# One of four token blocks of a PEER layer by gathered expert rows, three dense

### What does this kernel compute?

```python
def peer_layer(h, w_query, peer_keys1, peer_keys2, peer_u, peer_v):
    ...
    q = (hf @ w_query).reshape(t, PEER_HEADS, D_KEY)               # 8 heads
    s1 = jnp.einsum('thd,hnd->thn', q[..., :D_HALF], peer_keys1)   # 128 keys
    s2 = jnp.einsum('thd,hnd->thn', q[..., D_HALF:], peer_keys2)
    v1, i1 = lax.top_k(s1, PEER_TOPK)                              # 16
    v2, i2 = lax.top_k(s2, PEER_TOPK)
    ...
    sc, ci = lax.top_k(cand, PEER_TOPK)       # best 16 of the 16 x 16 sums
    ...
    idx = e1 * N_KEYS + e2                    # 8 x 16 = 128 of 16384 experts
    gates = jax.nn.softmax(sc, axis=-1)
    ...
        u = peer_u[ix]                        # rows of 1024
        a = jax.nn.gelu(jnp.einsum('td,thkd->thk', hx, u), approximate=False)
        vsel = peer_v[ix]
        return jnp.einsum('thk,thkd->td', gx * a, vsel)
```

### What does the change do?

The first block of 128 tokens no longer goes through the dense products. Its 128 expert numbers per token stay as an index (`index`), GpSimd gathers one row of `peer_u` and `peer_v` together (`expert_rows`, 2,048 floats) for each of the 128 tokens and each of the 128 picks, VectorE takes the dot with the token (`dot`) and, after gelu and gate on ScalarE (`weigh`), adds the value row (`add_value`) into two PSUM banks. The other three blocks stay dense: up matmuls have 384 columns, and down matmuls are token-major, one per block and half of the width (three blocks, two halves, three parts). In the down stage ScalarE makes the high parts of the weights in halves and GpSimd the low parts only. At the end the sums are copied out of PSUM and turned back by TensorE. Routing steps are spread among the one-hots in another way. The core of the diff:

```diff
-EARLY = (14, 12, 12, 10)
+EARLY = (18, 8, 8)
 TURNING = 2
-EXPS = (11, 5, 5, 5)
-AMONG = (16, 16, 16, 16)
+EXPS = (14, 0, 0)
+AMONG = (32, 32, 16)
+DENSE = (1, 2, 3)
+NEXT = (2, 3, 0)
+AHEAD = (0, 0, 90)
+DN = P * len(DENSE)
+ROWS = 9
...
+        ROW_PLANES = (48, 52, 56, 0, 4, 8, 12, 40, 44)
...
+            unsplit("w_query", lambda k: pe.wait_ge(shifted_ready, KC + k + 1), lambda k: plane(TMPH + k))
+            for k in range(KC):
+                last = nc.tensor.transpose(ps[:, 4 + k // 4, k % 4 * P:k % 4 * P + P], A[:, TMPH + k, 0:P], ident[:])
+            last.then_inc(tokens_ready, 1)
+            linear("w_query", "norm2", begun=True)
...
-                begun, last = three(ps[:, p % 2, :], (wh, wl), (hi("norm2", k), lo("norm2", k)), k == 0, k == KC - 1)
+                begun, last = three(ps[:, p % 2, 0:DN], (wh, wl), (hi("norm2", k)[:, dense], lo("norm2", k)[:, dense]),
+                                    k == 0, k == KC - 1)
...
-                    for d in range(8):
-                        begun, last = three(ps[:, d, :], (wh[:, d, :], wl[:, d, :]), (hi("mixed", s), lo("mixed", s)),
-                                            n == 0, n == NKEY - 1)
-                        if d == 0:
-                            begun.then_inc(tiles_started, 1)
+                    for b, bank in enumerate(DOWN_BANKS):
+                        for half in range(2):
+                            d = slice(4 * half, 4 * half + 4)
+                            begun, last = three(ps[:, bank + half, :],
+                                                tuple(part("mixed", s)[:, b * P:(b + 1) * P] for part in (hi, lo)),
+                                                tuple(w[:, d, :].rearrange("p b t -> p (b t)") for w in (wh, wl)),
+                                                n == 0, n == NKEY - 1)
+                            if b == 0 and half == 0:
+                                begun.then_inc(tiles_started, 1)
...
+            def turn_sums(j, b):
+
+                rows = A[:, SUM_PLANES[b]:SUM_PLANES[b] + 2, :].rearrange("p a t -> p (a t)")
+                return nc.tensor.transpose(ps[:, TURNED_BANKS[j], b * P:(b + 1) * P], rows[:, j * P:(j + 1) * P], ident[:])
+
+            pe.wait_ge(acc_taken, TB - 1)
+            for j in range(2):
+                for b in range(TB - 1):
+                    turn_sums(j, b)
+            pe.wait_ge(acc_taken, TB)
+            for j in range(2):
+                turn_sums(j, TB - 1).then_inc(out_turned, 1)
+            for j in range(2, KC):
+                for b in range(TB):
+                    last = turn_sums(j, b)
+                last.then_inc(out_turned, 1)
+            pe.wait_ge(residual_ready, RES["peer"] + 2)
...
+            def high_weights(n):
+
+                act.wait_ge(weights_loaded[n % RING], 16 * (n // RING + 1))
+                act.wait_ge(tiles_started, n - SPLIT + 2)
+                for half, ready in ((0, half_ready), (1, whi_ready)):
+                    b = slice(4 * half, 4 * half + 4)
+                    fn(whi[n % SPLIT][:, b, :], ring[n % RING][:, b, :], ACT.Copy).then_inc(ready, 1)
+
+            def weigh(n):
+
+                act.wait_ge(dots_ready, n + 1)
+                fn(shares[:, n:n + 1], dots[:, n:n + 1], ACT.Gelu).then_inc(gelu_ready, 1)
+                act.wait_ge(gelu_ready, n + 1)
+                fn(shares[:, n:n + 1], shares[:, n:n + 1], ACT.Copy, scale=gates[:, n:n + 1]).then_inc(share_ready, 1)
 
...
+            for m in range(NKEY):
+                if m + 2 < NKEY:
+                    high_weights(FIRST["down"] + m + 2)
+                if m + 4 < NKEY:
+                    high_mixed(m + 4)
+                if m == POS_AT:
+                    act.wait_ge(route_ready, 4)
+                    act.dma_start(plane(POS).bitcast(I32), positions).then_inc(pos_loaded, 16)
+                if m == SIN_AT:
+                    act.wait_ge(rope_in, 1)
+                    fn(plane(SIN), plane(SIN), ACT.Sin)
+                    fn(plane(COS), plane(COS), ACT.Sin).then_inc(rope_out, 1)
+                if m >= 1:
+                    weigh(m - 1)
+            weigh(P - 1)
+            for b in range(TB):
+                if b == 0:
+                    act.wait_ge(row_used, P)
+                else:
+                    act.wait_ge(sums_ready, b)
+                bank = DOWN_BANKS[b - 1] if b else 2
+                fn(A[:, SUM_PLANES[b]:SUM_PLANES[b] + 2, :], ps[:, bank:bank + 2, :], ACT.Copy).then_inc(acc_taken, 1)
...
+            def one_hot(tb, tok):
+
+                dve.wait_ge(onehot_free, tb * P + tok + 1)
+                t = slice(tok, tok + 1)
+                v.tensor_scalar(hot2[:, tok % 4, :], grid, turned[:, 1, t], None, ALU.is_equal)
+                v.tensor_scalar(hot1[:, tok % 4, :], grid, turned[:, 0, t], turned[:, 2, t], ALU.is_equal,
+                                ALU.mult).then_inc(onehot_ready, 1)
+
+            def mix(n):
+
+                dve.wait_ge(ring_loaded[n % 8], 16 * (n // 8 + 1))
+                dve.wait_ge(gates_loaded[n // 4 % 2], 16 * (n // 8 + 1))
+                a = A[:, UR + n % 8, 0:DN].rearrange("p (b t) -> p b t", b=len(DENSE))
+                v.tensor_tensor(a, a, gate_ring[:, n // 4 % 2, :, n % 4 * P:n % 4 * P + P], ALU.mult)                    .then_inc(mixed_ready, 1)
+
+            def low_mixed(n):
+
+                dve.wait_ge(mixed_hi, n + 1)
+                v.tensor_tensor(lo("mixed", n % 4)[:, 0:DN], A[:, UR + n % 8, 0:DN],
+                                hi("mixed", n % 4)[:, 0:DN].bitcast(F32), ALU.subtract).then_inc(mixed_lo, 1)
+
+            def dot(n):
+
+                dve.wait_ge(rows_loaded[n % ROWS], 16 * (n // ROWS + 1))
+                u = row_buffer(n)[:, 0:D]
+                v.scalar_tensor_tensor(out=u, in0=u, scalar=1.0, in1=tokens, op0=ALU.mult, op1=ALU.mult,
+                                       accum_out=dots[:, n:n + 1]).then_inc(dots_ready, 1)
+
+            def add_value(n):
+
+                dve.wait_ge(share_ready, n + 1)
+                values = row_buffer(n)[:, D:2 * D].rearrange("p (a t) -> p a t", a=2)
+                by = shares[:, n:n + 1]
+                if n == 0:
+                    ins = v.tensor_scalar(row_sums, values, by, None, ALU.mult)
+                else:
+                    dve.wait_ge(row_used, n)
+                    ins = v.scalar_tensor_tensor(out=row_sums, in0=values, scalar=by, in1=row_sums, op0=ALU.mult,
+                                                 op1=ALU.add)
+                ins.then_inc(row_used, 1)
+
...
+            for i in range(ROUTE_STEPS):
+                route_step(DENSE[0], i)
+            for tb in range(len(DENSE)):
+                step = AHEAD[tb]
+                for i in range(step):
+                    route_step(NEXT[tb], i)
                 dve.wait_ge(route_taken, tb + 1)
-                if tb + 1 < TB:
-                    taken("keys", 8 + tb * 2 + 3)
                 for tok in range(P):
...
-            mix(0)
-            with dve.Fori(0, NKEY // 8 - 1) as i:
-                for n in range(8):
-                    mix(n + 1, i)
-                    low_mixed(n, i)
-            for n in range(NKEY - 8, NKEY):
-                if n + 1 < NKEY:
-                    mix(n + 1)
-                low_mixed(n)
+                    one_hot(tb, tok)
+                    until = AHEAD[tb] + (EXPED - AHEAD[tb]) * (tok + 1) // P
+                    while step < until:
+                        route_step(NEXT[tb], step)
+                        step += 1
+                for i in range(EXPED, ROUTE_STEPS):
+                    route_step(NEXT[tb], i)
+            for n in range(4):
+                mix(n)
+                if n:
+                    low_mixed(n - 1)
+            mix(4)
+            low_mixed(3)
+            dve.wait_ge(tokens_taken, 1)
+            for m in range(NKEY):
+                dot(m)
+                if m >= 2:
+                    add_value(m - 2)
+                if m + 4 < NKEY:
+                    low_mixed(m + 4)
+                if m + 5 < NKEY:
+                    mix(m + 5)
+                if m == ROPE_AT:
+                    rope_angles()
+            for n in range(P - 2, P):
+                add_value(n)
             for j in range(KC):
-                dve.wait_ge(sums_ready, j + 1)
-                v.scalar_tensor_tensor(out=X[:, j, :], in0=ps[:, j, :], scalar=ada_col(GATE2, j), in1=X[:, j, :],
-                                       op0=ALU.mult, op1=ALU.add).then_inc(residual_ready, 1)
+                dve.wait_ge(out_turned, j + 1)
+                v.scalar_tensor_tensor(out=X[:, j, :], in0=ps[:, TURNED_BANKS[j], :], scalar=ada_col(GATE2, j),
+                                       in1=X[:, j, :], op0=ALU.mult, op1=ALU.add).then_inc(residual_ready, 1)
 
...
+            def low_weights(n):
+
+                raw, h, rest = ring[n % RING], whi[n % SPLIT], wlo[n % SPLIT]
+                pool.wait_ge(half_ready, n - FIRST["down"] - 1)
```

(207 more changed lines are left out.)

107 lines of the change are left out of this document (56 added, 51 removed).

### Where does the old version spend its time?

One profiled execution on the slowest core, in us unless ns is written; L12 is line 12 of the kernel. 1 busy time (PEld: TensorE's weight loads), 2 busy tenths in 40 slices (PEclk: granted clock), 3 DMA queues, 4 the chain that ended last, 5 costly groups with the idle time before them and its releaser, 6 DMA issues. The chain is left out here.

```text
span 3378.9 us, 44826 instructions
## 1 busy us (share of the span) xinstructions
PE 3274.0 (97%) x15420; PEld 2658.8 (79%) x15420; DVE 1952.9 (58%) x3122; ACT 796.6 (24%) x1357; POOL 1936.7 (57%) x1152
## 2 busy tenths in 40 slices
PE   6999999999999999999999998999999999899998
PEld 5767888888888878888888766788877888688886
DVE  8762659485885557777777344423236788533225
ACT  2232222121222111111111243322124554222103
POOL 5435654646455566666666432466656665366674
PEclk9999999999999999999999999999999999999999
DMA  7322333636353575555555210222222111122232
GB/s 288 150 75 81 118 126 117 228 109 235 111 221 121 181 260 198 190 198 189 188 189 197 75 57 32 81 96 96 100 87 87 63 63 51 63 93 98 95 106 75
DMA packets 141178, 438.30 MB, mean 130 GB/s; under 512 B 13600, under 2 KB 13728, under 8 KB 136864
## 3 DMA queue, kind: packets, MB, share of 16 engines
q1 hardware_dynamic: 82544, 301.62, 25.3%
q10 hardware_dynamic: 58544, 135.55, 11.4%
HBM read 367.91 MB, written 69.21 MB: 129 GB/s over the span
## 5 line engine op out<-in xcount | busy, mean ns | idle before, releaser
L2279 POOL TENSOR_SCALAR whi<-ring 128x1024 fp32r<-128x1024 f32 x510 | 555.2, 1089 | 1384.6 <-issue 665.4
L2281 POOL TENSOR_TENSOR wlo<-ring,whi 128x1024 fp32r<-128x1024 f32 x510 | 1300.0, 2549 | 42.6
L443 PE MATMUL ps<-norm_hi,whi 128*128 128x512 f32 x1288 | 551.1, 428 | 2.7 <-POOL wlo L2281 1.5
L445 PE MATMUL ps<-norm_hi,wlo 128*128 128x512 f32 x1288 | 505.2, 392 | 0.0
L444 PE MATMUL ps<-norm_lo,whi 128*128 128x512 f32 x1288 | 503.6, 391 | 0.0
L443 PE MATMUL ps<-mixed_hi,whi 128*128 128x512 f32 x1024 | 399.1, 390 | 2.7 <-DVE mixed_lo L1958 2.7
L444 PE MATMUL ps<-mixed_lo,whi 128*128 128x512 f32 x1024 | 399.1, 390 | 0.0
L445 PE MATMUL ps<-mixed_hi,wlo 128*128 128x512 f32 x1024 | 398.9, 390 | 0.0
L1954 DVE TENSOR_TENSOR A<-A 128x512 f32<-128x512 f32 x128 | 353.9, 2765 | 20.8 <-DMA A<-gate_map 20.0
L443 PE MATMUL ps<-mix_hi,whi 128*128 128x512 f32 x744 | 290.7, 391 | 0.0
L445 PE MATMUL ps<-mix_hi,wlo 128*128 128x512 f32 x744 | 289.4, 389 | 0.0
(11 more groups left out here) (350 smaller groups left out, 5283.6 us busy)
## 6 DMA issues: line engine op xcount, KB each, us to landing
ring<-stream SPq DMA_DIRECT2D x519, 512.0 KB, 3.2
gelu_map<-A ACTq DMA_DIRECT2D x128, 256.0 KB, 2.1
gate_map<-A ACTq DMA_DIRECT2D x16, 2048.0 KB, 11.9
A<-gelu_map ACTq DMA_DIRECT2D x128, 256.0 KB, 3.1
A<-gate_map ACTq DMA_DIRECT2D x32, 1024.0 KB, 6.4
A<-ada_w SPq DMA_DIRECT2D x10, 2048.0 KB, 7.9
A<-ada_w SPq DMA_DIRECT2D x4, 1024.0 KB, 23.4
X<-x_in SPq DMA_DIRECT2D x1, 2048.0 KB, 20.0
```

The source lines that it names most:

```text
L443: first = mm(out_, lh, rh, start=start, stop=False)
L445: return first, mm(out_, ll, rh, start=False, stop=stop)
L2279: g.tensor_scalar(h[:], raw[:], 1.0, 0.0, ALU.mult, ALU.add).then_inc(whi_ready, 1)
L2281: g.tensor_tensor(rest[:], raw[:], h[:].bitcast(F32), ALU.subtract).then_inc(split_ready, 1)
```

### How fast was the old version?

| | before |
|---|---|
| median of 3 runs | 3380.03 us |
| span of the profiled execution | 3378.9 us |
| TensorE busy | 3274.0 us (97%) |
| VectorE busy | 1952.9 us (58%) |
| GpSimd busy | 1936.7 us (57%) |
| ScalarE busy | 796.6 us (24%) |
| mean DMA rate over the span | 130 GB/s |

### What was expected?

TensorE was to bound the up stage; queue traffic and VectorE's waits behind GpSimd the down stage. From 3380 us, 170 less up, 60 more down and 15 more for the ends gave 3285 us, range 3210 to 3390.

### Did it help?

Run time went down by 5.2%.

The changed kernel takes 3204.24 us (median of 4 runs, 3200.54 to 3210.18), 0.9483 of the time before (95% interval 0.9467 to 0.9499): 176 us less.

The account below looks back on a forecast made before the run.

Parts of the forecast that it names:

- the right sign: Whole kernel: forecast to get faster, chance 0.82; within 0.2% had 0.03 and slower 0.15.
- forecast 170 us less: Up stage: matmuls of 384 instead of 512 columns and fewer one-hots save 160 plus 30 us, less 20 us of stall.
- scaled to 4.15: Up stage: matmuls shrunk from 512 to 384 columns scale to about 0.17 us each, 4.1 to 4.2 us a tile.
- had allowed 20: Up stage: 20 us of stall, for the third block's one-hot pairs coming eight to a tile with routing between them.
- forecast 60 us more: Down stage: 5.5 to 6.5 us a tile, likeliest 5.9, against 5.43 before, despite TensorE needing only 4.07 us.
- 15 us for the ends: Down stage's added work: token rows, evictions and turning the sums back cost about 15 us.
- the floor of 5.5 us for the queues: Down stage: about 1.95 MB a tile at q1's rate of about 353 GB/s takes 5.5 us.
- the 0.4 us above it: Down stage: the likeliest tile time was put at 5.9 us, above the queues' 5.5 us.
- VectorE's own work: Down stage: 1,024-wide dot and add take 1.5 us each at most, from a 0.75 us row for 512 elements.
- VectorE waits behind GpSimd: Down stage: operations with two SBUF operands wait for GpSimd, whose subtraction takes 2.7 us and which also issues each gather.
- The other side of the forecast: Down stage: GpSimd and VectorE nearly always exclude one another, or gather issue is dear: 7.2 us a tile, kernel about 3450 us.

### Why the forecast had the right sign and half of the size

**The main cause.** TensorE set the pace of both stages before, and the change takes a quarter of the columns from its up matmuls, a quarter of the one-hot products and a quarter of its down matmuls (18 instead of 24 a tile). Of the 176 us, 146 come from the up stage (824 to 678 us), where TensorE still sets the pace and so nearly all of the saving counts. Only 31 us come from the down stage (702 to 671 us): there TensorE could go at 4.06 us a tile instead of 5.43, which would be 175 us, but 5.08 us is the pace because of what the gathered block asks of the queues, VectorE and GpSimd.

**Up stage, forecast 170 us less: right mechanism, a little too much.** Where no one-hots come between, ScalarE's gelus follow one another every 4.3 us or so, where the forecast had scaled to 4.15, about 20 us over 128 tiles. TensorE was idle for 31 of 678 us (2 of 824 before), where the forecast had allowed 20: 16 us of it waiting for VectorE's one-hots and 12 us for ScalarE's gelus, which themselves waited for stores of gelu outputs (57 us in all).

**Down stage, forecast 60 us more and 15 us for the ends: here the forecast failed.** It was to take 5.9 us a tile, above the 5.43 of before, and takes 5.08; 0.8 us over 128 tiles is the 105 us by which this term is off. The up stage, 24 us short of its forecast, hides part of that in the sum. The step that failed is the floor of 5.5 us for the queues. Two parts of the term were mis-sized, and one was right:

- The queues. The forecast divided 1.95 MB a tile by 353 GB/s, the weight queue's bytes over its share of busy time, and got 5.5 us as a floor. The queues can do 410 GB/s in this mix: with VectorE's dot cut to an eighth, and also with the order of ScalarE and VectorE changed alone, they ran at 408 to 410 GB/s and then set 4.76 to 4.84 us a tile. So the floor was 0.7 us a tile too high, and the 0.4 us above it were judged, not added up. A mean over the whole span was taken for a ceiling. The Trainium skill, "DMA: Bandwidth & Descriptors", section "Where 436 GB/s comes from", puts the ceiling of the sixteen ports at about 435 GB/s; the windows of 100 us in these runs reach at most 413 GB/s, near it and not above. The same section of the Trainium skill has the HBM side bind transfers between HBM and SBUF at about 358 GB/s; these runs, of one core, do not bear that out, with 404 to 413 GB/s over hundreds of us. The kernel before showed as much for a moment, at the end of its up stage (last number of the row, GB/s):

```profile
1180.00:1190.00 10.00, 10.00 (x46) 8.29 (x45) 0.00 (x0) 1.19 (x2) 6.26 (x4) 1.00 1.04 411
```

- VectorE's own work. Dot and add of 1,024 elements were given up to 1.5 us each; undisturbed they took 1.21 and 1.28 us.
- VectorE waits behind GpSimd: right, and shown. With GpSimd's subtractions cut to 8 of 128 columns, VectorE's mix fell from 1.39 to 0.55 us and its low part from 1.33 to 0.57 us, at unchanged work, and the kernel took 3167.46 us. The Trainium skill, "SBUF — State Buffer", section "SBUF: two separate sides", says that an operation of VectorE with two SBUF inputs and one of GpSimd that reads SBUF exclude one another for the whole instruction. The traces agree: the mix ended 0.41 us after GpSimd's half did, and the add, with one operand in PSUM, kept 1.28 us in every run.

**What sets 5.08 us.** Three limits lie close together, and a ring of waits on top of them. TensorE allows 4.06 us (half of the gathered bytes and short subtractions together: 3071.74 us). VectorE and GpSimd, holding each other up, allow 4.35 us (half of the gathered bytes alone: 3122.78 us, 81 us less than the changed kernel; VectorE without idle time, only its mix held up). For that 4.35 us a rival stands untested: in the same run ScalarE's weight part mostly waited until TensorE began a tile, GpSimd's halves followed it, and TensorE's next tile began 0.13 us after these, a round of 4.37 us as well; shorter subtractions relieve both. The queues allow about 4.8 us.

The changed kernel is above all three, because ScalarE's list chains VectorE's mix to the next weight tile: mix, mixed high part, weight high part, GpSimd's halves, and behind these the next low part and mix, 4.4 to 6.5 us a turn (from the end of one mix to the end of the next) in the trace and 5.08 on average. Taking the mixed high part and the low part behind it one turn later, with all bytes and operations kept, opened that ring and gave 3175.37 us, 29 us less, and then the queues were the limit. Why one turn in four takes 6.5 us is open; ScalarE issues a load of the gate map (0.74 us) as often, but no run took that out.

How the stage falls into the ring is a reading of the traces, not shown by a run of its own. The changed kernel has two stretches of 4.37 us a tile (1072 to 1098 and 1172 to 1221 us of the span). Each ends in a wait of VectorE for a load of the gate map, 3.9 and 6.4 us, and behind the second the kernel stays in the slow rhythm, even where no operation waits for a transfer any more. With half of the bytes it returns to the fast one after the start. That fits the 81 us, more than the 29 us that opening the ring alone gave.

**The other side of the forecast**, 7.2 us a tile if GpSimd and VectorE exclude one another through nearly all of their work, did not come: a gather kept GpSimd for 1.1 to 1.2 us on average (1.8 us at most), a dot begun 0.19 us into one still took its 1.21 us, and GpSimd was busy for 521 of 671 us.

### What carries over to other kernels?

A relief of the engine that sets the pace is worth what the next limit leaves of it, so price that limit stage by stage, and take a queue's ceiling from the fastest stretch of a trace and not from bytes over the busy share of the whole. Where several engines stand near 100%, look for a ring: follow what each one's wait ended on until the first comes round again, and time several turns, as they need not be alike. If their mean is longer than every engine's own list, a buffer of distance in one engine's order can buy time without any work saved, as the 29 us here.

### What did the runs show that had not been expected?

An operation of VectorE can be held up by two of GpSimd's in a row: in the changed kernel a low part of 384 columns that takes 0.55 us alone took 2.69 us, from 1503.84 to 1506.53, across both halves of a subtraction.

```profile
1498.87 1.64 DVE L2018 TENSOR_TENSOR A<-A 128x384 f32<-128x384 f32 x1
...
1500.43 2.28 DVE L2030 SCALAR_TENSOR_TENSOR A<-A 128x1024 f32<-128x1024 f32 x1
...
1503.56 1.30 POOL L2439 TENSOR_TENSOR wlo<-ring,whi 128x512 fp32r<-128x512 f32 x1
...
1503.84 2.69 DVE L2023 TENSOR_TENSOR mixed_lo<-A,mixed_hi 128x384 fp32r<-128x384 f32 x1
...
1504.81 1.30 POOL L2441 TENSOR_TENSOR wlo<-ring,whi 128x512 fp32r<-128x512 f32 x1
...
1506.45 0.55 DVE L2018 TENSOR_TENSOR A<-A 128x384 f32<-128x384 f32 x1
```

This is the changed kernel's own timeline at one of the long turns, 6.49 us from the end of one mix to the end of the next. The low part (L2023) began 0.28 us into the first half and ended 0.42 us after the second, so at the change of halves the one that had waited was not let in. Nor had it been expected that fewer bytes alone would shorten VectorE's operations (low part 1.33 to 0.55 us, dot 1.43 to 1.21 us; the mix rose from 1.39 to 1.64 us) without any of them waiting for a transfer in either run.
